# Stick-breaking attention: triangle and tail products from two rounded parts of the softplus

**Profiler page.** How to read it: one execution, slowest core, us unless ns; L and a number is a source line. 1 busy time by engine, 2 the same in 40 slices (tenths; PEclk the granted TensorE clock), 3 DMA queues, 4 the chain that set the end, 5 groups by cost and what they waited for, 6 DMA issues and landing times.

```text
span 3955.1 us, 52981 instructions
## 1 busy us (share of the span) xinstructions
PE 3834.2 (97%) x21462; PEld 2916.5 (74%) x21462; DVE 2653.4 (67%) x3293; ACT 1912.5 (48%) x2724; POOL 581.7 (15%) x656
## 2 busy tenths in 40 slices
PE   8999999999999999999999889999999999999999
PEld 5776567787776567787753467888888888888887
DVE  4336866676336876644245572989889868898898
ACT  4226765423326765423346543544545655444454
POOL 0010111101001111201028851000000440000010
PEclk9999999999999999999999999999999999999999
DMA  4111000152110100021100011112111101111111
GB/s 184 52 46 31 17 1 1 65 210 99 62 46 24 24 1 1 33 101 70 56 33 1 4 44 51 67 54 75 43 54 64 54 33 54 66 52 54 64 54 64
DMA packets 56147, 208.31 MB, mean 53 GB/s; under 512 B 14560, under 2 KB 15200, under 8 KB 43872
## 3 DMA queue, kind: packets, MB, share of 16 engines
q1 hardware_dynamic: 41648, 150.25, 10.9%
q10 hardware_dynamic: 14256, 54.67, 3.9%
HBM read 188.12 MB, written 12.58 MB: 51 GB/s over the span
## 4 chain that ended last, share of the span: by engine, by line
PE 88%; DVE 6%; ACT 3%; issue 2%; POOL 1%; DMA 0%; ACTq 0%; DVEq 0%; POOLq 0%
PE ps L1645 34%; PE ps L945 15%; PE ps L1354 3%; PE ps L1179 3%; PE ps L1181 3%; PE ps L1180 3%; PE ps L1045 2%; PE ps L1407 2%; PE ps L1310 2%; PE ps L1396 2%; PE ps L1295 2%; PE ps L1325 1%; PE ps L1062 1%; PE ps L1011 1%; PE ps L1450 1%
## 5 line engine op out<-in xcount | busy, mean ns | idle before, releaser
L1645 PE MATMUL ps<-x_piece1hi,w_piece1hi 128*128 128x512 f32 x672 | 262.3, 390 | 0.2 <-DVE x_piece1lo L3372 0.2
L1645 PE MATMUL ps<-x_piece0hi,w_piece0hi 128*128 128x512 f32 x672 | 262.3, 390 | 0.0
L1645 PE MATMUL ps<-x_piece0hi,w_piece0lo 128*128 128x512 f32 x672 | 261.5, 389 | 0.0
L1645 PE MATMUL ps<-x_piece0lo,w_piece0hi 128*128 128x512 f32 x672 | 261.5, 389 | 0.0
L1645 PE MATMUL ps<-x_piece1lo,w_piece1hi 128*128 128x512 f32 x672 | 261.4, 389 | 0.0
L1645 PE MATMUL ps<-x_piece1hi,w_piece1lo 128*128 128x512 f32 x672 | 261.4, 389 | 0.0
L1645 PE MATMUL ps<-x_piece2hi,w_piece2lo 128*128 128x512 f32 x672 | 261.4, 389 | 0.0
L1645 PE MATMUL ps<-x_piece2lo,w_piece2hi 128*128 128x512 f32 x672 | 261.4, 389 | 0.0
L1645 PE MATMUL ps<-x_piece2hi,w_piece2hi 128*128 128x512 f32 x672 | 261.4, 389 | 0.0
L945 PE MATMUL ps<-n_hi_m,w_lo 128*128 128x512 f32 x608 | 238.3, 392 | 0.0
L2783 DVE TENSOR_REDUCE small<-ps 128x1 f32<-128x1024 f32 x128 | 154.6, 1214 | 32.0 <-PE ps L1354 31.9
(11 more groups left out here) (464 smaller groups left out, 10366.3 us busy)
## 6 DMA issues: line engine op xcount, KB each, us to landing
w<-in_wstream SPq DMA_DIRECT2D x87, 1024.0 KB, 4.9
arena<-in_wstream SPq DMA_DIRECT2D x40, 1024.0 KB, 4.9
arena<-in_wstream ACTq DMA_DIRECT2D x16, 1024.0 KB, 5.5
out<-h ACTq DMA_DIRECT2D x32, 256.0 KB, 2.5
h<-in_na_bias ACTq DMA_DIRECT2D x6, 1152.0 KB, 5.1
h<-in_xT SPq DMA_DIRECT2D x2, 2048.0 KB, 18.1
m<-in_wstream SPq DMA_DIRECT2D x4, 1024.0 KB, 17.4
h<-in_xT ACTq DMA_DIRECT2D x4, 1024.0 KB, 11.7
```

Source lines behind the costliest of these rows:

```text
L1645: last = mm(dst[:, e, :], a_part[:, pair, k, f], b_part[:, k, :], start=(n in FRESH and half == 0 and k == 0 and t == 0), stop=(half == 1 ...
```

**Timings so far.**

| what | value |
|---|---|
| median time | 3960.54 us (3 runs, 3960.5 to 3968.14) |
| profiled execution: its time, its span | 3956.89 us, 3955.1 us |
| busy TensorE, VectorE, ScalarE, GpSimd | 97%, 67%, 48%, 15% |
| granted TensorE clock, mean of the span | 0.991 |
| the stage of the change | about 2029 to 2246 us of the span |

**Reference program.**

```python
z = jnp.einsum('bhqd,bhkd->bhqk', qb, kf) * scale
causal = key_pos[None, :] < q_pos[:, None]
log_beta = jax.nn.log_sigmoid(z)
log_1m_beta = jnp.where(causal, jax.nn.log_sigmoid(-z), 0.0)
tail = lax.cumsum(log_1m_beta, axis=3, reverse=True) - log_1m_beta
w = jnp.where(causal, jnp.exp(log_beta + tail), 0.0)
return jnp.einsum('bhqk,bhkd->bhqd', w.astype(v.dtype), v)
```

**Modification.** The softplus values are split in two: ScalarE copies them rounded to a 32-bit format (F32R) into `sb_hi`, which lies in the weight buffers, and VectorE subtracts that from them into `sb_lo`, also F32R. The triangle and the tail sums are each done twice, with the high and the low part, and with matrices in F32R (`sb_tri`, `sb_ones`); the tail sums write all 128 rows at once, with zeros in the half that belongs to the other head. On ScalarE the high part of the next unit comes behind the key exponential, and the softplus passes run two units ahead. On TensorE the scores run three units ahead, behind the values. One weight load waits until the stage has ended.

```diff
+                if j == BREAK_FREED_AT:
+                    sp.wait_ge(sems["av_done"], SB_U)
                 sp.dma_start(w[j % 2][:, :], a["wstream"][STREAMED[j]]).then_inc(sems[f"w_loaded{j % 2}"], 16)
...
                 def tails(u):
-                    pe.wait_ge(sems["sp_done"], T.since("sp_done", u + 1))
-                    for j in range(2):
-                        last = mm(ps[:, 2 * (u % 3) + j, 0:width], sb_tri, sb_l[:, u % 3, j, 0:width],
-                                  start=False, stop=True, skip_group_check=True)
+                    parts = (sb_hi[u % 3], sb_lo[:, u % 3, :, :])
+                    for key, x in zip(("sp_hi", "sp_lo"), parts):
+                        pe.wait_ge(*on(key, u + 1))
+                        for j in range(2):
+                            last = mm(ps[:, 2 * (u % 3) + j, 0:width], sb_tri[:, :], x[:, j, 0:width],
+                                      start=False, stop=True, skip_group_check=True)
                     last.then_inc(sems["tri_done"], 1)
                     if kt:
...
-                        for j in range(2):
-                            last = mm(ps[64 * j:64 * j + 64, 7, 0:width], ones[:, 0:64], sb_l[:, u % 3, j, 0:width],
-                                      start=True, stop=True, skip_group_check=True)
+                        for part, x in enumerate(parts):
+                            for j in range(2):
+                                last = mm(ps[:, 7, 0:width], sb_ones[:, 64 - 64 * j:192 - 64 * j], x[:, j, 0:width],
+                                          start=(part == 0 and j == 0), stop=(part == 1 and j == 1))
                         last.then_inc(sems["tail_done"], 1)
...
-                scores(0)
-                scores(1)
+                for u in range(3):
+                    scores(u)
                 for u in range(SB_U + 1):
                     if u < SB_U:
                         tails(u)
-                    if u + 2 < SB_U:
-                        scores(u + 2)
                     if u:
                         values_of(u - 1)
+                    if u + 3 < SB_U:
+                        scores(u + 3)
...
+                def softplus_high(u):
+                    act.wait_ge(sems["sp_done"], T.since("sp_done", u + 1))
+                    nc.scalar.activation(sb_hi[u % 3][:, :, 0:width], sb_l[:, u % 3, :, 0:width], ACT.Copy).then_inc(sems["sp_hi"], 1)
+
                 softplus_log(0)
+                softplus_high(0)
+                softplus_log(1)
                 for u in range(SB_U):
-                    if u + 1 < SB_U:
-                        softplus_log(u + 1)
                     act.wait_ge(sems["tri_done"], T.since("tri_done", u + 1))
...
                     nc.scalar.activation(sb_w[:, u % 2, :, 0:width], ps[:, 2 * (u % 3):2 * (u % 3) + 2, 0:width], ACT.Exp)\
                         .then_inc(sems["w_done"], 1)
+                    if u + 1 < SB_U:
+                        softplus_high(u + 1)
                     if kt:
...
+                    if u + 2 < SB_U:
+                        softplus_log(u + 2)
...
+                def softplus_low(u):
+                    dve.wait_ge(*on("sp_hi", u + 1))
+                    V.tensor_tensor(out=sb_lo[:, u % 3, :, 0:width], in0=sb_l[:, u % 3, :, 0:width],
+                                    in1=sb_hi[u % 3][:, :, 0:width].bitcast(F32), op=ALU.subtract).then_inc(sems["sp_lo"], 1)
...
                 bounded(1)
+                softplus_low(0)
                 for u in range(SB_U + 1):
                     if u + 1 < SB_U:
                         softplus(u + 1)
                     if u + 2 < SB_U:
                         bounded(u + 2)
+                    if u + 1 < SB_U:
+                        softplus_low(u + 1)
                     if u:
                         add_values(u - 1)
```

More of the change, by code:

```diff
@@ L152 @@
          "read_dve": ("df_inverse", 64), "q_sum": ("lay_added", 28), "t_form": ("lay_free", 64), "unit_linear": ("low_done", 48),
-         "unit_done": ("log_done", 48), "n_made": ("lat_hi", 2 * 24), "t_ln": ("lat_lo", 2 * 24), "ple_hi": ("t_hi", 12), "ple_lo": ("t_split", 12)}
+         "unit_done": ("log_done", 48), "n_made": ("lat_hi", 2 * 24), "t_ln": ("lat_lo", 2 * 24), "ple_hi": ("t_hi", 12), "ple_lo": ("t_split", 12), "sp_hi": ("lat_main", 48),
+         "sp_lo": ("lat_ss", 48)}
 LATER.update({f"q_in{i}": (f"ada_first{i}", 32) for i in range(4)})
@@ L459 @@
                    for layer in range(L) for b in range(2)}
+BREAK_FREED_AT = L * LAYER_STREAMED + 8
 DIFFERENTIAL_AT = {LAYER_STREAMED * layer + LAYER_STREAMED - GATE_BLOCKS - OUT_BLOCKS: layer for layer in range(L)}
@@ L674, in build @@
         sb_mask, at = region(arena, sb_end, 2, P)
-        sb_tri, at = region(arena, at, P)
+        sb_tri, at = rounded_at("sb_tri", "arena", ARENA, at, P), at + P
         s5_bb, at = region(arena, at, 2, S5_G * S5_GH)
@@ L678, in build @@
         s5_turn, at = region(arena, at, 256)
+        sb_ones, at = rounded_at("sb_ones", "arena", ARENA, at, 192), at + 192
         assert at <= ARENA, at
+        sb_lo = rounded_at("sb_lo", "arena", ARENA, sb_at, 3, 2, HALF)
+        sb_hi = [rounded_at(f"sb_hi{i}", f"w{i // 2}", BLK, i % 2 * S, 2, HALF) for i in range(3)]
         s5_c, _ = region(rope_cos, 0, 2, S5_G * S5_GH)
@@ L2220, in _ @@
             phase_end()
-            with T.span(low_done=SB_U, log_done=SB_U, tri_done=SB_U, tail_done=SB_LATER[-1], w_done=SB_U,
+            with T.span(low_done=SB_U, log_done=SB_U, sp_done=SB_U, tri_done=SB_U, tail_done=SB_LATER[-1], w_done=SB_U,
                         e_done=SB_LATER[-1], av_done=SB_U, scaled_done=SB_LATER[-1]):
@@ L2229, in softplus_log @@
                     nc.scalar.activation(x, x, ACT.Ln, bias=1.0).then_inc(sems["log_done"], 1)
+                def softplus_high(u):
+                    hp, hf, kt, q0, _ = SB_UNITS[u]
+                    width = (hf + 1) * HALF - q0
+                    act.wait_ge(sems["sp_done"], T.since("sp_done", u + 1))
+                    nc.scalar.activation(sb_hi[u % 3][:, :, 0:width], sb_l[:, u % 3, :, 0:width], ACT.Copy).then_inc(sems["sp_hi"], 1)
                 softplus_log(0)
+                softplus_high(0)
+                softplus_log(1)
                 for u in range(SB_U):
@@ L3122, in _ @@
             dve.wait_ge(sems["sb_masks"], T.next("sb_masks", 16))
-            V.scalar_tensor_tensor(out=sb_tri, in0=sb_mask[:, 0, :], scalar=-1.0, in1=ident, op0=ALU.mult,
+            V.scalar_tensor_tensor(out=sb_tri[:, :], in0=sb_mask[:, 0, :], scalar=-1.0, in1=ident, op0=ALU.mult,
                                    op1=ALU.subtract)
+            for i in range(3):
+                V.tensor_scalar(sb_ones[:, 64 * i:64 * i + 64], ones[:, 0:64], float(i == 1), None, ALU.mult)
             dve.wait_ge(sems["loads"], T.next("loads", 16 * 4))
```

**After the run.** The edit hardly moved the run time (+0.3%).

The kernel after takes 3976.51 us (median of 7 runs, 3972.36 to 3981.64) against 3964.03 us for the kernel before in the same comparison (7 runs, 3960.5 to 3968.14). The ratio is 1.003, with a 95% interval of 1.0021 to 1.004: some 12 us slower, where 21 us faster was forecast.

The account below looks back on a forecast made before the run. The bound of the attention stretch was to move from TensorE to ScalarE: 170 us work + 12 wait + 8 filling and draining + 5 collisions = 195 us instead of 216, so 3960.5 becomes 3940 us, 3929 to 3953 eight times in ten.

Parts of the forecast that it names:

- TensorE bounds the stage before: Attention stretch of the kernel before: TensorE sets the pace, busy 201.85 of 216.00 us.
- The products get cheaper by 45 us: TensorE's triangles and tail sums: 1.09 us saved per triangle (36), 0.19 us per tail sum (28), 45 us in all.
- ScalarE reaches 170 us, VectorE 156 us: Attention stretch: the added copy costs ScalarE 38 us, the subtraction VectorE 44 us, giving these busy times.
- GpSimd stays at 167 us: Attention stretch: GpSimd's busy time stays at its 167.00 us, right behind ScalarE.
- collisions of four nearly balanced engines: Attention stretch: an allowance of 5 us added to ScalarE's 170 us.
- ScalarE then sets the pace, 195 us: Attention stretch after the change: the bound moves from TensorE to ScalarE, 195 us instead of 216.
- Its wait for VectorE's maximum: ScalarE's copy right behind the key exponential needs VectorE's maximum: 0.25 us of wait a unit, 12 us.
- The way to a slower kernel: ScalarE waits out the subtraction in every unit: stretch 222 us, kernel 3967 us; any slower result had chance 0.04.

**Why the prediction was wrong.**

The forecast was 3940 us, 21 us faster; measured were 3976.51 us, 12 us slower than the 3964.03 us of the kernel before. The main cause: the new subtraction, which makes the low part of the split softplus values, reads two SBUF tiles on VectorE, and it collides with GpSimd, which works beside it through table steps (its work for the next stage) and the scaling of the output. In 43 of the 48 subtractions an instruction of GpSimd starts, and it ends only after the subtraction does. GpSimd went from 581.7 to 609.4 us of busy time over the kernel, and became what the attention stage waits for. The evidence is a pair of kernels in which TensorE holds the triangles until the low part is there and a maximum of the same size stands in the subtraction's place: with one of its inputs in PSUM the kernel took 3960.82 us and GpSimd 582.0 us, with both in SBUF 3980.88 us and 611.1 us. These two price the collision only; their low part holds other values, so neither is a repaired kernel.

- "TensorE bounds the stage before" held: with GpSimd's table steps moved behind the loop of units the kernel before still needed 218.0 us for the attention part (first score product to last addition of values), 205 of them busy on TensorE, against 221.4 us with them.
- "The products get cheaper by 45 us" was too high. Four products of a full unit cost 0.89 us in the forecast. At full clock the triangles take 1.03 us and the tail sums 1.00 us, start to start, in the kernel after with its table steps moved behind the loop (rows below). By the forecast's own sum that is 36 x (1.98 - 1.03) + 28 x (1.08 - 1.00) = 36 us. TensorE's busy time, with the steps behind the loop in both kernels, fell by less still, from 204.98 to 182.07 us, and not to the 157 us forecast.
- "ScalarE reaches 170 us, VectorE 156 us" was right for ScalarE (166 us). VectorE took 165 us in the kernel after, and 154 us where the collision was out of the way.
- "GpSimd stays at 167 us" is the step that failed. Over the whole attention part GpSimd went from 171 to 200 us. The forecast took an engine whose code does not change for an engine whose time does not change. Its 5 us for "collisions of four nearly balanced engines" came from no row; moving one input of one operation to PSUM gave back 20 us.
- The same step also counted GpSimd by busy time alone, and in a stretch that left out its last 4 us. In the stage after, 200.14 of 235.00 us are busy; the other 35 us are one wait of 16.6 us for the first tail exponential, and some 18 us spread over 274 instructions, 0.07 us each. With the 171 us of the kernel before, that makes about 171 + 18 + 17 = 206 us without any collision, an estimate from these rows, and already over the 195 us forecast. GpSimd had less room than its busy share showed.
- "ScalarE then sets the pace, 195 us" came out at 203.0 us with GpSimd's table steps behind the loop, where lines of ScalarE and VectorE led the chain of waits. ScalarE was idle for 37.5 of these 203.0 us, and the forecast had allowed 25. Its wait for VectorE's maximum before the copy that makes the high part, 12 of these 25 us in the forecast, was 15.5 us there and 28.3 us in the kernel after. Without the steps in the loop the change is worth 15 us of the 21 forecast (218.0 - 203.0).
- The way to a slower kernel that the forecast named, ScalarE waiting out the subtraction in every unit (44 us), is not what happened: its key exponentials waited 26.0 us in all for the triangles in the kernel after, and 15.5 us with the table steps behind the loop and the subtraction in place, where the attention part took 203.0 us. Waiting for the low part is dear when it is forced, though: holding the triangle of the high part for it cost some 10 us (213.4 against 203.0 us, with the table steps behind the loop; the first also has one input in PSUM).
- TensorE's clock, 0.99 before and 0.89 after in the stage, was at 0.97 with the table steps behind the loop, and at 0.95 with the steps in place, the triangles held and one input in PSUM. At the lower of its two levels (1.2 instead of 2.4 GHz) products take longer: the triangles of one full unit of the kernel after took 1.98 us, start to start, at a granted clock of 0.50, against 1.03 us at 1.00. That adds to the loss; how much of the 235.8 us it holds by itself was not separated.
- What is shown and what stays open: with the table steps in the loop the change cost 14.4 us of the attention part, with the steps behind it the change saved 15.0 us, so some 29 us hang on the steps. The exchange of one input accounts for 17.8 us of the attention part in the pair of kernels with held triangles (236.8 against 219.0 us). How the rest divides between the steps' own time and the lower clock stays open.

The products at full clock, in the kernel after with its table steps behind the loop (timeline; high and low triangles, high and low tail sums, values):

```profile
2053.70 0.73 PE L1459 MATMUL ps<-sb_hi,sb_tri 128*128 128x512 f32 x2
2054.27 0.63 PE L1459 MATMUL ps<-sb_lo,sb_tri 128*128 128x512 f32 x2
2054.73 0.61 PE L1467 MATMUL ps<-sb_hi,sb_ones 128*128 128x512 f32 x2
2055.19 0.61 PE L1467 MATMUL ps<-sb_lo,sb_ones 128*128 128x512 f32 x2
2055.73 1.08 PE L1479 MATMUL ps<-arena 128*64 128x512 f32 x4
```

The slow triangles in the kernel after (timeline):

```profile
2157.27 1.20 PE L1459 MATMUL ps<-sb_hi,sb_tri 128*128 128x512 f32 x2
...
2158.26 1.05 PE L1459 MATMUL ps<-sb_lo,sb_tri 128*128 128x512 f32 x2
...
2159.25 1.46 PE L1479 MATMUL ps<-arena 128*64 128x512 f32 x4
```

**What to carry to other kernels.**

When a change gives VectorE an operation with both inputs in SBUF, look at what GpSimd does at that time, and price its instructions as stretched: here a table step of 0.61 us that started inside the operation lasted until about 0.5 us after it. An input from PSUM avoided it here. Before calling an engine idle enough, take its gaps between instructions and its first wait into its sum, not its busy time alone, and read it up to its own last instruction. When several engines come out near the same load, any one of them can become the bound, also the one that the change does not touch.

**What the runs showed of the hardware.**

- A table step of GpSimd (128x256 in float32) takes 0.61 to 0.73 us alone and 1.5 to 1.7 us when it starts early inside VectorE's subtraction of 128x1024. In the kernel after, 38 instructions of this size started inside a subtraction, and they ended 0.47 to 0.61 us after it. Three scalings of 128x512, which take 1269 ns alone, ended 1.15 to 1.16 us after it. With one input of VectorE's operation in PSUM the steps keep their time: one kind takes 731 ns on average, against 971 ns with both inputs in SBUF and all else the same.
- The collision runs both ways: the subtraction of 128x1024 takes 1225 ns undisturbed and 1483 ns on average in the kernel after. One took 2321 ns; it started 0.04 us into a scaling of 1.28 us.
- Such a collision lengthens two engines at once: over the attention part with the table steps in the loop, moving one input of VectorE's operation to PSUM took GpSimd from 200.35 to 172.04 us of busy time and VectorE from 165.51 to 154.35 us.
